# A hybrid decoder layer on one core: the SSM's input columns projected ahead of the heads, its scan started in the projection stage, and its Toeplitz kernels kept apart from attention's buffers

### What is the reference?

```python
xn = rms_norm(x, norm1_g)
u, q, k, v, qm = split(xn @ w_in)              # 512 | 256 | 128 | 128 | 256 columns
# S5: per group of 16 channels a complex state of 64, s[t] = lam * s[t-1] + B u[t]
y = Re(C s) + d_skip * u ; y = gelu(y) ; y = y * sigmoid(y @ w_glu + b_glu)
# window attention (128 keys, sinks) and attention to 256 memory tokens, 4 heads each
q, k = rope(rms_norm(q)), rope(rms_norm(k))
o_swa = softmax_with_sink(q k^T / 8) v
mk, mv = split(rms_norm(mem) @ w_mem_kv) ; o_mem = softmax(rms_norm(qm) rms_norm(mk)^T / 8) mv
h = x + concat([y, o_swa, o_mem]) @ w_out
# PEER: per token 8 heads pick 16 of 16384 experts; two rows of 1024 are gathered for each
y = h + sum_k gate_k * gelu(u_tab[e_k] . rms_norm(h)) * v_tab[e_k]
```

### What was edited?

In `project`, the u columns of all five tiles are projected first (its own weight buffer, one bank per tile, w_in loaded in two parts); the gains of x^T go from VectorE to ScalarE; W's transposes, the gather of u, its transposes and the sums V come out of `blend` and stand around the first tile's head projection; the other tiles' heads follow, and GpSimd runs 36 of 64 scan steps meanwhile. In `blend`, ZK, mask, MT and the caches have buffers that allow attention to start without MT, and the sample units come later. Cut to its core:

```diff
+SCANNED = 36
+def scan_steps(pool, K, s_g, n, lo, hi):
+
+    for j in range(lo, hi):
+        if n:
+            pool.wait_ge(s_g, n)
+        pool.tensor_tensor(K.prod[:, :, :, :], K.A8[:, :, :, :], widen(K.SP[:, :, :, j], 1, 2), ALU.mult).then_inc(s_g, 1)
+        pool.wait_ge(s_g, n + 1)
+        pool.tensor_tensor(K.part[:, :, :], K.prod[:, :, 0, :], K.prod[:, :, 1, :], ALU.add).then_inc(s_g, 1)
+        pool.wait_ge(s_g, n + 2)
+        dst = K.SP[:, :, :, j + 1] if j + 1 < NJ else K.fin[:, :, :]
+        pool.tensor_tensor(dst, K.part[:, :, :], K.V[:, :, :, j], ALU.add).then_inc(s_g, 1)
+        n += 3
+    return n
 # project, transfers
-                    sp.dma_start(w_in[:, k, :], d["w_in"][:, k, :]).then_inc(s_k[k], 16)
+                    sp.dma_start(w_u[:, k, :], d["w_in"][:, k, 0:UW]).then_inc(s_k[k], 16)
+                sp.dma_start(w_z[:, :, :], d["w_in"][:, :, UW:UW + ZW]).then_inc(s_wz, 16)
+                for j in range(NT):
+                    sp.wait_ge(s_uo, j + 1)
+                    r = rows[j]
+                    sp.dma_start(d["u_scratch"][j * P:j * P + r, :], u[:r, j, :]).then_inc(s_us, 16)
+                sp.wait_ge(s_us, 16 * NT)
+                sp.dma_start(uch[0:NJ, :, :], us[0:SEQ, :].rearrange("(j t) c -> j t c", t=CH)).then_inc(s_uch, 16)
...
+                sp.wait_ge(s_ug, 1)
                 sp.dma_start(w_mem[:, :, :], d["w_mem"]).then_inc(s_m[1], 16)
+                sp.wait_ge(s_ut, len(ub))
+                sp.dma_start(memT, d["memT"]).then_inc(s_m[0], 16)
 # project, GpSimd
+                for j in range(2, NJOB):
+                    pool.wait_ge(s_ss, j - 1)
+                    src = d["x_tok"][j * P:j * P + rows[j], :] if j < NT else d["mem_tok"][:, j - NT, :]
+                    pool.dma_start(x[:rows[j], j % 2, :], src).then_inc(s_x[j], 16)
...
+                pool.wait_ge(s_ve, len(vb))
+                n = scan_steps(pool, K, s_g, 1, 0, SCANNED)
 # project, ScalarE
+                def gain(k):
+                    act.wait_ge(s_k[k], 32)
+                    act.activation(xT[:, k, :], xT[:, k, :], ACT.Copy, scale=g1[:, 0, k:k + 1]).then_inc(s_gain, 1)
...
+                for j in range(NT):
+                    row_norm(j)
+                for j in range(NT):
+                    r = rows[j]
+                    act.wait_ge(s_rstd, j + 1)
+                    act.wait_ge(s_um, j + 1)
+                    if j < NT - 1:
+                        ins = act.activation(u[:r, j, :], pp[:r, j, :], ACT.Copy, scale=rstd[:r, j:j + 1])
...
+                row_norm(NT)
+                row_norm(NT + 1)
+                for n in range(8):
+                    act.wait_ge(s_wt, n + 1)
+                    act.activation(WT[:, n // 4, (n % 4) * 4:(n % 4) * 4 + 4, :],
+                                   pp[:, wbank[n], :].rearrange("p (g j) -> p g j", j=P), ACT.Copy).then_inc(s_we, 1)
+                heads_out(0)
...
+                head_std(0)
+                for j in range(1, NJOB):
+                    heads_out(j)
+                    head_std(j)
+                    out_of_transposes(j - 1)
 # project, VectorE, behind the tables of L and bb
+                state_inputs(0)
+                for j in range(3):
+                    rstd_of(j)
+                state_inputs(1)
+                for j in range(3, NT):
+                    rstd_of(j)
+                step(state_outputs(0))
+                rstd_of(NT)
+                rstd_of(NT + 1)
+                dve.wait_ge(s_uch, 48)
+                dve.tensor_copy(ug.rearrange("p g (t c) -> p g t c", c=C), uch.rearrange("p t (g c) -> p g t c", c=C))\
+                    .then_inc(s_ug, 1)
+                state_outputs(1).then_inc(s_Q, 1)
+                dve.wait_ge(s_small, 32)
+                for j in range(NJOB):
+                    heads(j)
 # project, TensorE
+                for k in range(KD):
+                    pe.wait_ge(s_k[k], 32)
+                    pe.wait_ge(s_gain, k + 1)
+                    for j in range(NT - 1):
+                        mm = pe.matmul(pp[:, j, :], xT[:, k, j * P:(j + 1) * P], w_u[:, k, :],
+                                       start=(k == 0), stop=(k == KD - 1))
...
+                for n in range(8):
+                    pe.wait_ge(s_W, n // 4 + 1)
+                    if n >= 3:
+                        pe.wait_ge(s_we, n - 2)
+                    for m in range(4):
+                        mm = pe.transpose(pp[:, wbank[n], m * P:(m + 1) * P],
+                                          W[:, n // 4, (n % 4) * 4 + m, :, :].rearrange("p t c -> p (t c)"), K.ident[:, :])
+                    mm.then_inc(s_wt, 1)
+                heads(0)
+                pe.wait_ge(s_ug, 1)
+                for n, gs in enumerate(ub):
...
+                for n, gs in enumerate(vb):
...
+                for j in range(1, NJOB):
+                    heads(j)
+                    transposes(j - 1)
 # blend
-        units = [("win", 0), ("win", 1), ("win", 2), ("swin", 4), ("win", 3), ("mem", 0), ("smem", 4), ("mem", 1), ("mem", 2), ("mem", 3)]
+        units = [("win", 0), ("win", 1), ("win", 2), ("win", 3), ("mem", 0), ("mem", 1), ("swin", 4), ("mem", 2), ("smem", 4), ("mem", 3)]
+                sp.dma_start(K.wg[:, 0:4, :], d["w_glu"]).then_inc(K.s_wg, 16)
+                sp.dma_start(kcT, d["kcT"]).then_inc(s_cache, 16)
+                sp.dma_start(vc, d["vc"]).then_inc(s_cache, 16)
...
+                sp.wait_ge(s_mt, 16 * CH)
                 sp.dma_start(mcT, d["mcT"]).then_inc(s_cache, 16)
...
+                n = scan_steps(pool, K, s_g, 0, SCANNED, NJ)
...
-                pe.wait_ge(s_ke, 8)
-                pe.wait_ge(s_ve, len(vb))
+                pe.wait_ge(s_ke, 4)
                 scores(0)
                 scores(1)
+                pe.wait_ge(s_ke, 8)
                 turn(0)
...
-                dve.wait_ge(s_mt, 16 * CH)
                 maxima(0)
```

More of the change, by code:

```diff
@@ L41 @@
 COLS = NJ + NSEQ
+NC = NJ + 2 * NSEQ
+SCANNED = 36
 ROWH, ROWK = 6, 10
@@ L130, in project @@
         rs = S.sb("rs", [P, ROWH, HD])
-        zn = S.sb("zn", [P, 4, ROWK * HD])
-        pz = [S.ps(f"pz{i}", [P, 3 * 512]) for i in range(2)]
-        pt = S.ps("pt", [P, 2 * 512])
+        NZ = 3
+        zn = S.sb("zn", [P, NZ, ROWK * HD])
+        pp = S.ps("pp", [P, 8, 512])
+        w_u = r1
+        uch = r1[0:NC, :, :]
+        w_mem = r1
+        u = r2[:, :, :].rearrange("p g x -> p (g x)")[:, 0:NT * UW].rearrange("p (j c) -> p j c", j=NT)
+        ug = r2[0:NC, :, :]
+        memT = r2[:, :, :].rearrange("p g x -> p (g x)")[:, 0:KD * MEM].rearrange("p (k m) -> p k m", k=KD)
+        x = K.U[:, :, :].rearrange("p g j -> p (g j)")[:, 0:2 * D].rearrange("p (j c) -> p j c", j=2)
+        tmp = K.V[:, :, :, :].rearrange("p r g j -> p (r g j)")[:, 0:GP * (CH + 1) * C]\
+            .rearrange("p (g t c) -> p g t c", g=GP, c=C)
+        s_g1 = S.sem("g1_landed")
         s_small = S.sem("small_landed")
@@ L147, in project @@
         s_rstd = S.sem("rstd")
+        s_um = S.sem("u_projected")
+        s_uo = S.sem("u_evacuated")
+        s_us = S.sem("u_stored")
+        s_uz = S.sem("chunks_zeroed")
+        s_uch = S.sem("chunks_landed")
+        s_ug = S.sem("chunks_grouped")
+        s_ut = S.sem("u_turned")
+        s_ue = S.sem("u_out")
+        s_W = S.sem("w_made")
+        s_wt = S.sem("w_turned")
+        s_we = S.sem("w_out")
+        s_Q = S.sem("tables_made")
+        s_vm = S.sem("inputs_summed")
+        s_ve = S.sem("inputs_out")
+        s_g = S.sem("pool_chain")
         s_mm = S.sem("projected")
         s_z = S.sem("evacuated")
-        s_u = [S.sem(f"u_stored{i}") for i in range(2)]
         s_hs = S.sem("head_squares")
@@ L155, in project @@
         s_te = S.sem("transposes_out")
+        s_pk = S.sem("prompt_keys_stored")
         s_out = S.sem("stored")
@@ L160, in project @@
         rows = ROWS + [P, P]
+        UB, VB = 6, 3
+        ub = [range(i, min(i + UB, G)) for i in range(0, G, UB)]
+        vb = [range(i, min(i + VB, GP)) for i in range(0, GP, VB)]
+        wbank = [5, 6, 7, 5, 6, 7, 5, 6]
+        ubank = [7, 5, 6, 7, 5, 6]
+        vbank = [7, 5, 6, 7, 5, 6]
+        zcols = pp[:, 0:4, :].rearrange("p b x -> p (b x)")
+        pz = [zcols[:, 0:1024], zcols[:, 1024:2048]]
+        pt = pp[:, 5:7, :].rearrange("p b x -> p (b x)")
         with S.block() as block:
@@ L170, in _ @@
                     if k == 3:
-                        sp.dma_start(x[:, 0, :], d["x_tok"][0:P, :]).then_inc(s_x[0], 16)
+                        for j in range(2):
+                            sp.dma_start(x[:, j, :], d["x_tok"][j * P:(j + 1) * P, :]).then_inc(s_x[j], 16)
+                sp.dma_start(w_z[:, :, :], d["w_in"][:, :, UW:UW + ZW]).then_inc(s_wz, 16)
                 sp.dma_start(gains[:, :, :], d["gains"]).then_inc(s_small, 16)
                 sp.dma_start(rope[:, :, :, :], d["rope"]).then_inc(s_small, 16)
```

(140 more changed lines are left out.)

203 lines of the change are left out of this document (56 added, 147 removed).

### Where does the old version spend its time?

One profiled execution on the slowest core, in us unless ns is written; L12 is line 12 of the kernel. 1 busy time (PEld: TensorE's weight loads), 2 busy tenths in 40 slices (PEclk: granted clock), 3 DMA queues, 4 the chain that ended last, 5 costly groups with the idle time before them and its releaser, 6 DMA issues.

```text
span 1744.5 us, 15058 instructions
## 1 busy us (share of the span) xinstructions
PE 1472.5 (84%) x4385; PEld 648.7 (37%) x4385; DVE 1046.9 (60%) x2639; ACT 653.5 (37%) x1959; POOL 691.4 (40%) x747
## 2 busy tenths in 40 slices
PE   7964769998988989797989789898979798978877
PEld 4543356432333333333333333333333333333322
DVE  3853341546586675757575756667574758576644
ACT  2333232223343443434343434344343434343433
POOL 0006700123555434454544445344445354443531
PEclk9986669999989999999989999999999998999999
DMA  8127027259999999999999999999999999999996
GB/s 337 42 71 166 17 76 308 95 231 390 421 422 420 422 421 421 422 421 422 422 422 421 421 421 420 422 418 421 416 416 421 411 422 408 422 422 421 407 421 273
DMA packets 92674, 618.18 MB, mean 354 GB/s; under 512 B 11008, under 2 KB 16464, under 8 KB 21968
## 3 DMA queue, kind: packets, MB, share of 16 engines
q0 software_dynamic: 78592, 571.14, 79.2%
q1 hardware_dynamic: 14000, 46.09, 7.8%
HBM read 610.52 MB, written 5.19 MB: 353 GB/s over the span
## 4 chain that ended last, share of the span: by engine, by line
PE 32%; DMA 29%; DVE 17%; ACT 3%; issue 1%; POOL 0%; ACTq 0%
PE sb_peer_acc L1522 23%; DMA sb_peer_UV<-peer_uv,sb_peer_expert 17%; DMA sb_kept_V<-peer_uv,sb_peer_expert 13%; PE sb_peer_pq L1442 4%; DVE sb_peer_UV L1324 4%; DVE sb_kept_V L1324 3%; PE sb_peer_acc L1461 2%; ACT sb_peer_dg L1399 2%; DVE sb_peer_hot L1277 1%; DVE sb_peer_f L1280 1%; DVE sb_peer_idx L1220 1%; DVE sb_peer_idx L1228 1%; DVE sb_peer_left L1221 1%; PE sb_peer_psc L1461 1%; DVE sb_peer_val L1225 1%
## 5 line engine op out<-in xcount | busy, mean ns | idle before, releaser
L1522 PE MATMUL sb_peer_acc<-sb_peer_UV,sb_peer_dg 128*128 128x512 f32 (+1 forms) x1312 | 646.2, 629 | 116.0 <-ACT sb_peer_dg L1399 114.9
L1183 POOL DMA_INDIRECT sb_peer_UV<-peer_uv,sb_peer_expert x328 | 380.3, 1159 | 561.9 <-PE sb_peer_acc L1522 417.5
L1324 DVE CUSTOM_DVE_ANT_0 sb_peer_UV<-sb_peer_UV,sb_rows_xn 128x1024 f32<-128x1024 f32 x328 | 397.9, 1225 | 274.9 <-DMA sb_peer_UV<-peer_uv,sb_peer_expert 274.2
L1522 PE MATMUL sb_peer_acc<-sb_kept_V,sb_peer_dg 128*128 128x512 f32 (+1 forms) x864 | 424.1, 627 | 70.1 <-ACT sb_peer_dg L1399 69.6
L1522 PEld LDWEIGHTS sb_peer_acc<-sb_peer_UV,sb_peer_dg 128*128 128x128 f32 (+1 forms) x1312 | 241.9, 194 | 490.3 <-ACT sb_peer_dg L1399 244.9
L1389 ACT ACTIVATE sb_peer_ga<-sb_peer_a 128x1 f32<-128x1 f32 x544 | 110.0, 202 | 708.3 <-DVE sb_peer_a L1324 697.7
L1324 DVE CUSTOM_DVE_ANT_0 sb_kept_V<-sb_kept_V,sb_rows_xn 128x1024 f32<-128x1024 f32 x216 | 262.2, 1225 | 179.5 <-DMA sb_kept_V<-peer_uv,sb_peer_expert 179.2
L1183 POOL DMA_INDIRECT sb_kept_V<-peer_uv,sb_peer_expert x216 | 244.2, 1131 | 313.3 <-PE sb_peer_acc L1522 276.1
L1522 PEld LDWEIGHTS sb_peer_acc<-sb_kept_V,sb_peer_dg 128*128 128x128 f32 (+1 forms) x864 | 159.2, 193 | 312.9 <-issue 162.6
L1399 ACT ACTIVATE sb_peer_dg<-sb_kept_ident,sb_peer_wt 128x128 f32<-128x128 f32 (+1 forms) x544 | 216.0, 397 | 60.9 <-PE sb_peer_acc L1522 10.9
L1393 ACT ACTIVATE sb_peer_wt<-sb_peer_ga,sb_peer_gate 128x1 f32<-128x1 f32 x544 | 160.2, 294 | 18.7
(11 more groups left out here) (256 smaller groups left out, 1004.4 us busy)
## 6 DMA issues: line engine op xcount, KB each, us to landing
sb_peer_UV<-peer_uv,sb_peer_expert POOLq DMA_INDIRECT x328, 19.6
sb_proj_w_in<-w_in SPq DMA_DIRECT2D x8, 640.0 KB, 11.1
sb_kept_V<-w_out SPq DMA_DIRECT2D x1, 4096.0 KB, 15.5
sb_kept_V<-peer_uv,sb_peer_expert POOLq DMA_INDIRECT x216, 19.5
sb_proj_xT<-xT SPq DMA_DIRECT2D x8, 272.0 KB, 10.0
sb_proj_x<-x_tok SPq DMA_DIRECT2D x4, 512.0 KB, 12.6
sb_proj_w_mem<-w_mem SPq DMA_DIRECT2D x1, 2048.0 KB, 19.8
sb_blend_MT<-sb_rows_wq SPq DMA_DIRECT2D x8, 256.0 KB, 10.0
```

Source lines behind the costliest of these rows:

```text
L1183: pool.indirect_dma_start(slot(n).rearrange("p e c -> p (e c)"), None, d["peer_uv"], bass.IndirectOffsetOnAxis(ap=expert[:, at, s % QS:s % ...
L1324: dve.tensor_tensor_reduce(u, u, K.xn[:, order[k], :], 1.0, 0.0, ALU.mult, ALU.add, a[:, n % RW:n % RW + 1]).then_inc(s_dot, 1)
L1522: mm = pe.matmul(acc[k % 2][:r, c, :], dg[:, n % RD, 0:r], slot(n)[:, 1, c * 512:(c + 1) * 512], start=(s == 0), stop=(s == count[k] - 1))
```

### How long did it take before?

| | |
|---|---|
| time, median of 3 | 1747.07 us |
| lowest of the timed runs | 1744.81 us |
| span of the profiled execution | 1744.5 us |
| PE busy | 1472.5 us (84%) |
| DVE busy | 1046.9 us (60%) |
| ACT busy | 653.5 us (37%) |
| POOL busy | 691.4 us (40%) |
| HBM, mean over the span | 353 GB/s |

### Did it help?

New time over old: 0.989, so faster.

The changed kernel takes 1727.01 us (median of 4 runs, 1724.56 to 1730.05) against 1746.51 us (median of 4, 1744.81 to 1749.41): 19.5 us less, ratio 0.989 with a 95% interval of 0.9874 to 0.9906. The prediction was 1731 us, 1715 to 1743. The two profiled executions, one of each kernel, have spans of 1744.5 and 1728.2 us, 16.3 us apart.

A forecast was written before the change was run, and what follows sets the result against it. The prediction took a serial chain ahead of attention, with VectorE idling for MT, as the bound of the touched stretch: 30 - 13.4 - 5 + 4.5 = 16 us saved, giving 1731 us, range 1715 to 1743.

The forecast's parts named there:

- The wait is what ends the stretch before attention: Between projection's last store and attention's first maxima: a serial chain with VectorE idling 18.51 us for MT; 44 us become 14.
- The moved work is paid in full in the projection: TensorE bounds the projection in program order, so the W, U and V work adds its full 13.4 us there.
- 5 us of waits: In the projection: allowance for u's round trip and ScalarE's queue, mostly hidden by one tile's head projection; 25 if wrong.
- The round trip of u through DRAM: In the projection: splitting off u adds evict, store, gather and regroup, mostly hidden by one tile's heads; within the 5 us.
- ScalarE's queue: In the projection: W's evictions stand behind all row norms on ScalarE; counted within the 5 us left for waits.
- The start: Before TensorE's first matmul: half the weight bytes, but gains move to ScalarE; nothing of the 8.7 us counted as won.
- The sample unit's wait for its cache goes, 4.5 us: In attention: the sample unit comes later, MT and caches land behind six other units, so its 4.53 us wait goes.
- The early scan steps are worth nothing: GpSimd's scan lies beside attention before and after; moving 36 of its steps is worth nothing by itself.
- The experts are only shifted: The experts' stage behind attention is shifted in time, not changed.
- the release and the move: Around projection and attention: 30 us removed ahead of the maxima, against 13.4 us of moved work and 5 of waits.

### Why was the prediction right, and which terms were mis-sized?

**The main cause.** The kernel got faster because attention no longer waits for the Toeplitz copies MT. Adding that one wait to the changed kernel brought it back to 1750.27 us, with VectorE idle for 24.09 us on it; releasing attention in the old kernel, with its u columns left where they were, brought that one to 1717.95 us. The kernel before took 1744.99 us in that session, so the first is 5.3 us above it and the second 27.0 below, of which the changed order of attention's units makes 6.5 by itself. The change takes 1727.01 us against 1746.51. Its other half, projecting u first, costs 7 to 12 us: 1750.27 against 1738.46 us where attention waits for MT and the units have the new order in both, and 19.5 us of gain against 27.0 where it does not wait.

**The wait is what ends the stretch before attention: right.** The prediction put 44 us between the projection's last store and attention's first maxima, and said that 30 of them go. 28.24 went, from 44.08 to 15.84 us. What is left is the stage boundary, the making of the Toeplitz kernels (9.28 us instead of 7.16, with a granted clock of 0.74 from 136 to 146 us where the kernel before had 1.00 from 126 to 134), their eviction, and 3 us of additions and sample states on VectorE, from 147.19 to 150.22.

**The moved work is paid in full in the projection: right for the work, not for the waits.** Predicted were 13.4 us of TensorE work (turning W, turning u, summing V) and 5 us of waits, 18.4 together; the projection ends 16.07 us later. The work is 13.37 us as predicted. The waits came to less, and in another mix than was argued. The round trip of u through DRAM costs nothing, as u's transposes start without a wait. ScalarE's queue does cost: W's transposes stand 3.82 us for evictions behind row norms, and u's transposes 0.41 us for another eviction. The start loses 2.16 us (10.91 instead of 8.75), where nothing was counted. The sample tile, in two pieces, takes 1.7 us more (eight times 0.43 and 2.81 instead of 4.51). Against that, TensorE's waits for normed heads fell from 12.21 to 7.24 us, as VectorE no longer makes tables between the tiles; in the kernel before, a table from 89.92 to 97.53 us stood ahead of the sample tile's heads, for which TensorE then waited 5.63 us. These give 13.37 + 3.82 + 0.41 + 2.16 + 1.7 - 4.97 = 16.5.

**The sample unit's wait for its cache goes, 4.5 us: the step that missed.** The prediction had this wait vanish because the sample unit comes later. It went only in part: 1.57 of 4.53 us are left. The change also puts the two memory caches behind the MT copies, so their loads are issued at 174.15 and 174.94 us, and the code makes the unit wait for all four cache loads (`pe.wait_ge(s_cache, 64)`) although the first sample unit, the window's, reads only the two window caches. Attention became 4.71 us shorter all the same, which agrees with the term by chance. With the new order of the units alone, attention took 86.55 us instead of 94.55, and the kernel 6.5 us less, as this wait was gone and the unit's score matmuls ran at a higher clock (six of them in 1.93 us instead of 3.60). The whole change has 89.84 us, 3.3 more; 1.57 of them are the wait that is left, and the rest was not taken apart.

**The early scan steps are worth nothing: right.** With all 64 steps behind the stage boundary the kernel takes 1729.82 us, ratio 0.989 as with the change, and the scan ends 20 us ahead of its first reader, the y sums. The run cannot tell a few us from nothing, but the trace shows no wait for the scan.

**The experts are only shifted: right.** They take 1443.0 us against 1443.8. A term that was not in the sum is the y sums, which take 1.5 us longer since they start at the lower clock: their first four groups take 1.13, 1.13, 1.13 and 0.77 us instead of 0.66 each. The granted clock is 0.50 from 240 to 243 us; the kernel before had 1.00 from 256 to 276.

**The total is closer than its terms.** 16 us were forecast, and the two profiles are 16.3 apart (the medians 19.5). The stretch before attention gave 1.8 us less than was counted and the projection cost 2.3 us less; these misses cancel, and that is luck.

**What the prediction did not draw from its own terms.** It priced the release and the move together, 30 us against 18.4. Of the 30, about 13 were the work on W, u and V leaving the stretch before attention, so by its own terms the move alone paid 13 and cost 18. The old kernel with only attention released from MT shows it: there this stretch takes 25.26 us (117.69 to 142.95), so projecting u first shortens it by another 9.4 us to 15.84, for 16.7 us in the projection (117.69 to 134.38).

### What carries over to other kernels?

When a change joins several moves, price each by itself. Work moved from one stage to another pays only if the stage that takes it grows less than the other shrinks; here the one grew by 16.7 us and the other shrank by 9.4. Before reordering work, look at what a long wait protects. VectorE's 18.51 us for the MT copies were there only because two buffers shared memory; exchanging places in the same memory, with no byte more, took them away and, with the loads of two caches moved, was worth 20.5 us (1738.46 against 1717.95, both with the new order of units), where moving 13 us of TensorE's work cost more than it gained. A side task with 20 us to spare, as the scan, can stay where it is.

### What did the runs show of the hardware?

The MT copies are slow for their size. From 148 to 172 us of the changed kernel, in which they run nearly alone, the view of transfers shows the mean busy share of the DMA engines in tenths and what they moved, in 40 slices:

```profile
DMA  0037787777877787778787887778777777777787
GB/s 0 0 46 83 73 84 73 80 82 86 93 87 91 88 91 90 90 89 91 88 91 101 94 125 84 90 96 92 88 90 90 89 89 90 90 90 90 88 91 90
DMA packets 3981, 2.01 MB, mean 84 GB/s; under 512 B 112, under 2 KB 3978, under 8 KB 3978
...
sb_blend_MT<-sb_rows_wq SPq DMA_DIRECT2D x8, 256.0 KB, 10.0
```

2.01 MB in 3981 packets is some 500 bytes a packet; the engines are busy for seven or eight tenths and move about 90 GB/s, while the profile's slices in which the experts gather their rows show up to 423 GB/s. A copy of 256 KB lands 10.0 us after its issue, with others in flight; the eight take 26 us from the first issue (148.07) until the load that waits for all of them is issued (174.15). In the Trainium skill, "DMA: Bandwidth & Descriptors", section "Anatomy of one DMA — SWDGE (gpsimd) path", a transfer costs about 2.0 us and its bytes at 436 GB/s, measured on transfers from GpSimd's queue; for 256 KB that would be an estimate of 2.6 us. These copies take longer, and the measurement decides. They differ from that case in several ways, each from 16 partitions to 16, on another queue and in pieces of some 500 bytes; which of them makes the difference was not tested.

TensorE's clock sets part of what a stretch costs. The view of windows shows two stretches of the changed kernel: its length, the busy us of TensorE, its weight loads, VectorE, ScalarE and GpSimd, then the granted clock, the DMA share and GB/s.

```profile
220.00:240.00 20.00, 13.29 (x170) 11.83 (x170) 5.47 (x10) 4.95 (x15) 0.00 (x0) 0.50 0.00 1
240.00:260.00 20.00, 19.94 (x186) 14.38 (x188) 0.00 (x0) 4.52 (x8) 0.00 (x0) 0.91 1.01 421
```

TensorE is busy for 13.29 of the 20 us ahead of the y sums and is granted 0.50, the level of 1.2 GHz. The first groups of the y sums, from 240.06 us, still take 1.13 us each, the later ones 0.66; the 0.91 of the second stretch is a mean over both. By the Trainium skill, "TensorE: Matmul & The Clock Gate", section "What's actually happening", the clock has just these two levels and activity releases the throttle; the trace agrees with 0.50 here and 1.00 in the projection from 60 to 100 us. With MT released alone, the same 64 instructions of the gate's product took 15.76 us against 18.59 in the whole change: the granted clock is 1.00 there from 240 to 280 us, and 0.83 from 260 to 280 in the whole change.
